# Samples' attention scores moved from TensorE to VectorE, and the last layer norm of half the tokens taken on transposed sums

## The chip, the core and the metric

The kernel runs on one core of a Trainium2 chip. Its five engines are programmed by hand: TensorE (PE) multiplies matrices into PSUM, VectorE (DVE) and ScalarE (ACT) work element by element, GpSimd (POOL) and SyncE (SP) mostly issue DMAs. Each engine runs its own list of instructions strictly in order, and engines wait for one another on semaphores. The metric is the device time of one execution in microseconds (us); lower is better. Before the change it is 2486.84 us, the median of three runs.

## What is computed

One step of a hybrid decoder layer: 16 meta tokens and 512 prompt tokens, and beside them 8 samples of one new token each. The parts that the change touches are the attention of the samples (each keeps 256 of 1025 keys, gathered from a paged cache by index) and the last layer norm. All is float32.

```python
def attend(q, k_sel, v_sel, idx, q_pos):
    qg = q.reshape(B, Q, N_KV_HEADS, GROUP, HEAD_DIM)          # 8 heads, 4 key/value heads, 128 wide
    logits = jnp.einsum('bqkgd,bqnkd->bqkgn', qg, k_sel) * ATTN_SCALE
    dist = q_pos[None, :, None] - idx
    logits = jnp.where(dist >= 0, logits - slopes * dist, -jnp.inf)
    p = jax.nn.softmax(logits, axis=-1)
    return jnp.einsum('bqkgn,bqnkd->bqkgd', p, v_sel).reshape(B, Q, ATTN_WIDTH)

def layer_norm(x, g, b):
    mu = jnp.mean(x, -1, keepdims=True)
    var = jnp.mean(jnp.square(x - mu), -1, keepdims=True)
    return (x - mu) * lax.rsqrt(var + LN_EPS) * g + b

attn_o = attend(q, k_sel, v_sel, idx, pos_s)                   # samples: 8 x 1 x 1024
mix = concatenate([attn_o, hg_o]) @ w_out                      # 2048 x 2048
x = layer_norm(ALPHA * x + mix, ln1_g, ln1_b)
x = layer_norm(ALPHA * x + (silu(x @ wg) * (x @ wu)) @ wd, ln2_g, ln2_b)
```

## The kernel before

Activations lie turned in SBUF: the 128 partitions are 128 features, the columns are tokens (16 meta, 8 samples, 512 prompt tokens). Each float32 product is made of three passes over high and low halves (xh,wh; xl,wh; xh,wl); ACT writes the high half of a weight tile (wh), DVE the low half (wl, the "split"). Weight tiles are loaded by SP into a ring, and a tile's halves are made one to two tiles ahead of PE.

**The stretch called D1 here (824 to 985 us).** It multiplies rows 8 to 15 of the mixing matrix with the recurrence's output: eight weight tiles n = 0 to 7, two products each, written (n,0) and (n,1). A product has eight steps k = 0 to 7 of three pairs of matmuls, and the table `side` names other PE work that is put in front of a step k. In n = 0 to 3 this is the rest of the prompt's attention (`p_turn`, `pv`). In n = 4 to 7 each product carries one sample b = 2(n - 4) + i, on four places: `sg_turn` (k = 0, eight transposes of the gathered keys), `s_scores` (k = 2, slopes times distances, then four matmuls of 257 columns), `sp_turn` (k = 6, transposes of the probabilities) and `s_pv` (k = 7, sixteen matmuls of two columns). ACT's `sample_att` copies the transposed keys from PSUM and takes the exponentials, DVE's `sample_att` takes maximum and normalisation. POOL gathers keys and values of the samples with two indirect DMAs each, alternately, into two buffers each. DVE's `add_mix` adds a product to the residual `sacc`. The next stretch, D2, multiplies rows 0 to 7 of the same matrix with the attention's output, so it starts only when the last sample is in.

```python
side = {0: (lambda b=b: sg_turn(b),), 2: (lambda b=b: s_scores(b),),
        6: (lambda b=b: sp_turn(b),), 7: (lambda b=b: s_pv(b),)}
```

**The last loop (to 2463 us) and the tail.** The last part of the down projection is a loop over products u = 0 to 31. Products 0 to 15 are the 16 feature tiles for the samples and the first 256 prompt tokens (part 0), products 16 to 31 the same tiles for the second 256 tokens (part 1). ACT's `down_high` and DVE's `down_low` make the halves dh and dl of a weight tile, in two buffers; DVE's `take_last` adds a product to `sacc` and then to a running sum (ssum), ACT squares it, and DVE's `square_sum` adds the squares. While part 1 is multiplied, part 0 is normalised (`last_center`, `last_scale` on DVE, `affine` on ACT, at the iterations in `TILES_AT`), turned back by PE to token rows (`y_turn`, in four PSUM banks by turns), copied by ACT (`y_copies`) and stored by SP. Part 1 goes through the same steps after the loop: `last_sums`, a filler called `keep_awake`, 16 tiles of centre, scale and affine, `y_turn(1,q)`, copies, four stores.

Of the kernel before, what the change touches and what calls it, by code (L numbers as in the profile page):

```python
# [145 lines left out]

HIGH = places(split_order([("w", 0), ("xt", 5), ("xt", 6), ("w", 1), ("xt", 7), ("xt", 4), ("w", 2)], (3, 5)), S_E)
# [68 lines left out]
def program(  # L216
# [107 lines left out]
    qpad = at("qpad", [P, NG, NS, NH], F32, R_START + 33408)  # L324
# [109 lines left out]
    sq2 = at("sq2", [P, 2, NT], F32, 25728)  # L434
# [6 lines left out]
    SUMS, SQ, MU, RSTD, LND = (ssum1, ssum2), (sq1, sq2), (mu1, mu2), (rstd1, rstd2), (lnd1, lnd2)  # L441
# [5 lines left out]
    ytok = at("ytok", [P, NB, D], F32, 0)  # L447
# [70 lines left out]
    def y_bank(v):
        return (b6[:, :], b7[:, :], acc[:, 0, 1, :], acc[:, 1, 1, :])[v % 4]

    def y_place(v, q):

        cols = slice(512 * q, 512 * q + 512)
        if v >= 12:
            return ytok[:, y_chunk(v), cols]
        return ytok_s[:, cols] if v % 3 == 2 else ytok_a[:, v % 3, cols]
# [98 lines left out]
    def _(sp):  # L625
# [156 lines left out]
        for s in range(NQD - NQ + NU - 3):  # L782
# [11 lines left out]
        for part in range(2):  # L794
            for q in range(4):
                cols = slice(512 * q, 512 * q + 512)
                sp.wait_ge(sem("y_act"), y_units(part, q)[-1] + 1)
                rows = y_prompt[0, 2 * P * part:2 * P * part + 2 * P, cols].rearrange("(c p) d -> p c d", p=P)
                sp.dma_start(rows, (ytok_a[:, :, cols], ytok[:, 2:4, cols])[part]).then_inc(sem("y_out"), 16)
                if part == 0:  # L800
                    sp.dma_start(y_sample[:, 0, cols], ytok_s[:, cols]).then_inc(sem("y_out"), 16)
# [4 lines left out]
    def _(pool):  # L806
# [112 lines left out]
        for g in range(NG):  # L919
            pool.wait_ge(sem("kv_tok"), 4 * g + 2)  # L920
# [6 lines left out]
        for b in range(NS):  # L927
            for name, dst, src, used in (("keys_in", kgs, cache_k, "sg_turned"), ("gv", vgs, cache_v, "so_done")):
                if b >= 2:
                    pool.wait_ge(sem(used), b - 1)  # L930
                for blk in range(NBLK):
                    pool.indirect_dma_start(dst[:, b % 2, blk, :], None, src[0].rearrange("n s k d -> (n s) (k d)"),
                                            bass.IndirectOffsetOnAxis(ap=grow[:, blk, b:b + 1], axis=0))\
                        .then_inc(sem(f"{name}{b % 2}"), 16)
# [29 lines left out]
    def _(act):  # L964
# [263 lines left out]
        def take(g, j):  # L1228
# [9 lines left out]
            if j >= 2:  # L1238
                if j == 2 and g == 0:
                    act.wait_ge(sem("qpad_clear"), 1)  # L1240
                ch(act.activation(qpad[:, g, :, 2 * g + j - 2], src[:, 0, 0:NS], ACT.Copy, scale=ATTN_SCALE))
# [69 lines left out]
        def sample_att(b):  # L1311
            act.wait_ge(sem("sg_turned"), b + 1)
            act.wait_ge(sem("slog"), b)
            act.activation(kgT[:, :, 2 * P], knew[:, :, b], ACT.Copy)
            act.activation(kgT[:, :, 0:P], b4[:, :].rearrange("p (g k) -> p g k", g=NG), ACT.Copy)
            act.activation(kgT[:, :, P:2 * P], b5[:, :].rearrange("p (g k) -> p g k", g=NG), ACT.Copy).then_inc(sem("sgT"), 1)
            act.wait_ge(sem("sp_step"), 2 * b + 1)
            act.activation(ps[:, :], b6[0:NH, 0:KEEP_S + 1], ACT.Exp, bias=snm[:, 0:1], accum_out=snm[:, 1:2])\
               .then_inc(sem("sexp"), 1)
            act.wait_ge(sem("sp_turned"), b + 1)  # L1320
            act.activation(pTs[:, :], b7[:, 0:16], ACT.Copy).then_inc(sem("spT"), 1)
            act.wait_ge(sem("so_done"), b + 1)
            act.activation(attn_o[:, :, S0 + b], b7[:, 32:32 + NH], ACT.Copy).then_inc(sem("so_out"), 1)

        for n in range(8):
# [17 lines left out]
            else:  # L1343
# [194 lines left out]
        for k in range(KD):  # L1538
            affine(1, k)
            if k % 4 == 1 and k > 4:  # L1540
                y_copies(1, k // 4 - 1)
# [1408 lines left out]
```

## Time and profile before

| | |
|---|---|
| median of three runs | 2486.84 us (2484.83 to 2492.16) |
| the profiled execution | 2491.13 us |
| its span, first to last instruction | 2489.6 us |
| mean granted TensorE clock | 0.993 |
| PE busy | 2432.3 us (98%) |
| DVE busy | 1834.0 us (74%) |
| ACT busy | 1133.6 us (46%) |
| POOL busy | 213.5 us (9%) |
| D1, n = 0 to 3 | 824 to 892 us |
| D1, n = 4 to 7, the samples | 892 to 984.9 us |
| last product of the last loop ends | 2463 us |

The 1.5 us between span and time lie around the instructions. A row of a timeline gives start, duration, engine, line of the code, operation, written tile and read tiles, number of instructions, and in brackets how long the engine had sat idle and what released it. Durations of PE rows overlap a little, so the time of a step is read from the starts of neighbouring rows.

### The profile page before, as it was taken

The page shows a single profiled execution, that of the slowest core. Times are in us where ns is not written, and L with a number is a line of the kernel's source. Part 1 is how long each engine was busy: PE and PEld are TensorE (multiplying, and loading weights), DVE is VectorE, ACT ScalarE, POOL GpSimd, SP SyncE. Part 2 cuts the span into 40 slices and gives each one's busy share as a digit, 9 for nine tenths or more (in the row PEclk, how much of TensorE's full clock was granted, in tenths as well). Part 3 has the DMA queues.
Part 4 walks back from the last instruction along what each step waited for, and adds up shares of the span by engine and source line. Part 5 has one row for each costly group of instructions (what it writes and reads, how often), then busy time and mean ns, then how long its engine had stood idle before and what let it go on. Part 6 is the DMA issues. An engine that isn't in the chain of part 4 may idle for free.

```text
span 2489.6 us, 48191 instructions
## 1 busy us (share of the span) xinstructions
PE 2432.3 (98%) x19793; PEld 2381.1 (96%) x19793; DVE 1834.0 (74%) x2861; ACT 1133.6 (46%) x1942; POOL 213.5 (9%) x261
## 2 busy tenths in 40 slices
PE   6989999999999999999999999999999999999998
PEld 5979999999999988999999999999999999999997
DVE  7157777777767633588888788888877699999676
ACT  5244434343333423264545454444444465555446
POOL 2111111111000121000000000000000000000000
PEclk9999999999999999999999999999999999999998
DMA  5313343433332432432554445444443685666564
GB/s 154 109 52 95 100 113 94 111 103 102 104 94 86 137 110 82 131 120 93 170 164 132 162 141 168 142 155 161 134 136 127 204 285 191 200 214 212 159 173 132
DMA packets 352039, 345.46 MB, mean 139 GB/s; under 512 B 10272, under 2 KB 321936, under 8 KB 351312
## 3 DMA queue, kind: packets, MB, share of 16 engines
q1 hardware_dynamic: 334592, 284.84, 36.8%
q0 software_dynamic: 17264, 58.01, 7.5%
q8 instruction: 135, 2.21, 0.4%
q14 instruction: 48, 0.39, 0.1%
HBM read 288.88 MB, written 53.94 MB: 138 GB/s over the span
## 4 chain that ended last, share of the span: by engine, by line
PE 90%; DVE 4%; ACT 2%; DMA 1%; issue 1%; SPq 0%; POOL 0%; DVEq 0%; ACTq 0%
PE acc L2008 45%; PE acc L1569 30%; PE b L2008 7%; PE b L1553 2%; PE b L1731 1%; PE b L1846 1%; PE b L1902 1%; PE b L1752 1%; PE b L1922 1%; DMA draw<-in_w_down_dram 0%; DMA xtok<-in_x_prompt_dram 0%; PE b L1820 0%; DVE pl L2636 0%; ACT wh L975 0%; PE b L1749 0%
## 5 line engine op out<-in xcount | busy, mean ns | idle before, releaser
L1569 PE MATMUL acc<-xh,wh 128*128 128x260 f32 (+2 forms) x2112 | 446.6, 293 | 2.0 <-DVE xl L2557 2.0
L1403 ACT ACTIVATE ph<-pair 128x1024 fp32r<-128x1024 f32 x252 | 267.5, 1061 | 397.0 <-PE acc L2008 387.3
L1569 PE MATMUL acc<-xl,wh 128*128 128x260 f32 (+2 forms) x2112 | 429.3, 285 | 0.0
L1569 PE MATMUL acc<-xh,wl 128*128 128x260 f32 (+2 forms) x2112 | 428.6, 284 | 0.0
L2636 DVE TENSOR_TENSOR pl<-pair,ph 128x1024 fp32r<-128x1024 f32 x252 | 308.2, 1223 | 109.2 <-ACT ph L1403 107.5
L1569 PEld LDWEIGHTS acc<-xh,wh 128*128 128x128 f32 (+1 forms) x2112 | 328.2, 189 | 13.4 <-issue 9.6
L1569 PEld LDWEIGHTS acc<-xh,wl 128*128 128x128 f32 (+1 forms) x2112 | 327.8, 189 | 0.0
L1569 PEld LDWEIGHTS acc<-xl,wh 128*128 128x128 f32 (+1 forms) x2112 | 327.4, 189 | 0.0
L2008 PE MATMUL acc<-xh,ph 128*128 128x260 f32 x1008 | 287.1, 285 | 5.1 <-DVE pl L2636 5.1
L2008 PE MATMUL acc<-xl,ph 128*128 128x260 f32 x1008 | 286.5, 284 | 0.0
L2008 PE MATMUL acc<-xh,pl 128*128 128x260 f32 x1008 | 286.0, 284 | 0.0
L2008 PE MATMUL acc<-xt,pl 128*128 128x260 f32 x1008 | 285.0, 283 | 0.0
L2008 PE MATMUL acc<-xtl,ph 128*128 128x260 f32 x1008 | 284.9, 283 | 0.0
L2008 PE MATMUL acc<-xt,ph 128*128 128x260 f32 x1008 | 283.8, 282 | 0.5 <-DVE pl L2636 0.5
L2111 DVE TENSOR_TENSOR wl<-raw,wh 128x2048 fp32r<-128x2048 f32 x66 | 151.9, 2301 | 163.5 <-ACT wh L975 148.7
L2008 PEld LDWEIGHTS acc<-xh,ph 128*128 128x128 f32 x1008 | 190.8, 189 | 5.7 <-DVE pl L2636 5.7
L2008 PEld LDWEIGHTS acc<-xh,pl 128*128 128x128 f32 x1008 | 191.7, 190 | 0.0
L2008 PEld LDWEIGHTS acc<-xl,ph 128*128 128x128 f32 x1008 | 191.1, 190 | 0.0
L2008 PEld LDWEIGHTS acc<-xt,ph 128*128 128x128 f32 x1008 | 189.4, 188 | 0.9 <-DVE pl L2636 0.7
L2008 PEld LDWEIGHTS acc<-xt,pl 128*128 128x128 f32 x1008 | 189.7, 188 | 0.0
L2008 PEld LDWEIGHTS acc<-xtl,ph 128*128 128x128 f32 x1008 | 189.3, 188 | 0.0
L975 ACT ACTIVATE wh<-raw 128x2048 fp32r<-128x2048 f32 x67 | 127.9, 1908 | 118.2 <-PE acc L1569 117.8
(519 smaller groups left out, 5630.4 us busy)
## 6 DMA issues: line engine op xcount, KB each, us to landing
raw<-in_w_in_dram SPq DMA_DIRECT2D x52, 1024.0 KB, 5.7
pair<-in_w_gate_dram SPq DMA_DIRECT2D x42, 1024.0 KB, 5.1
pair<-in_w_up_dram SPq DMA_DIRECT2D x42, 1024.0 KB, 5.2
draw<-in_w_down_dram SPq DMA_DIRECT2D x32, 1024.0 KB, 5.4
drow<-in_w_down_dram SPq DMA_DIRECT2D x32, 768.0 KB, 4.9
raw<-in_w_out_dram SPq DMA_DIRECT2D x16, 1024.0 KB, 5.4
t_dram<-thigh POOLq DMA_DIRECT2D x16, 910.0 KB, 5.9
t_dram<-tlow POOLq DMA_DIRECT2D x16, 520.0 KB, 9.5
```

The lines of the kernel that those rows point to most:

```text
L975: act.activation(high_of(s)[:, :], raw[:, s.odd, :], ACT.Copy).then_inc(sem("h_split"), 1)
L1403: act.activation(ring_of(n)[0], weights_of(n), ACT.Copy).then_inc(sem("h_split"), 1)
L1553: return nc.tensor.transpose(out, in_, ident[b:b + k, b:b + k])
L1569: ins = mm(acc[0:rows, t.odd, half, 0:n_], a, b[:, kx0 + k, lo + half * n_:lo + half * n_ + n_], start=(k == 0 and n == 0), stop=(k == kt ...
L1731: last = mm(b7[0:w, P * c + SUB * i:P * c + SUB * i + SUB], et[:, off + c * w:off + c * w + w], qd[:, R0 + P * c + SUB * i:R0 + P * c + SU ...
L1752: last = mm(b5[:, S0 + b:S0 + b + 1], ss[:, b, :], hq[:, S0 + b:S0 + b + 1], start=True, stop=True)
L1846: mm(out, v[:, c, :], pT[:, :, P * c:P * c + P], start=(c == 0), stop=False)
L1902: last = mm(out, qpad[:, g, b, :], kgT[:, g, :], start=False, stop=(g == NG - 1))
L1922: last = mm(out, vgs[:, b % 2, blk, P * g:P * g + P], pTs[:, 8 * blk + 2 * g:8 * blk + 2 * g + 2], start=(blk == 0), stop=(blk == NBLK - 1))
L2008: ins = mm(out, a, b, start=first and n == 0, stop=last and n == 2, skip_group_check=True)
L2111: V.tensor_tensor(low_of(s)[:, 0:n], raw[:, s.odd, 0:n], fr(high_of(s)[:, 0:n]), ALU.subtract)\
L2636: V.tensor_tensor(low_, weights_of(n), fr(high_), ALU.subtract).then_inc(sem("l_split"), 1)
```

## The change

Two parts of the kernel are rewritten.

**The samples' scores.** PE no longer transposes keys or multiplies them. For a sample b, POOL loads its eight query rows from a small table in DRAM to all partitions (`qrow`, 512 KB) and gathers the keys. DVE's `score(b)` multiplies them (qk) and sums over the head's 128 features (sc), for the two blocks of 128 keys. The queries get into DRAM by eight DMAs (`q_dram<-qall`, 1024 elements of 4 bytes each), which POOL issues two at a time in front of the stores of keys and values of a group. Four samples form a batch t: PE's `s_scores(t)` transposes their scores by a product with the identity on top of slopes times distances, and the new token's score (`qnew`) is added in the same bank; soft max, `sp_turn` and the new token's share run once per batch on 32 rows, and `s_pv` stays one per sample. ACT's `sample_probs(t)` sits in its queue until the batch's last `s_pv` is done. Three fills with zero (distS, nsl, ps) stand in `sample_rows`, ahead of D1.

```diff
+SCORE_AT = {2: (0,), 3: (1,), 4: (2, 3), 5: (4, 5), 6: (6, 7), 7: ()}
+SOFT_AT = {5: 0, 7: 1}
...
         for g in range(NG):
+            pool.wait_ge(sem("qkv_in"), 4 * g + 4)
+            for h in range(2 * g, 2 * g + 2):
+                pool.dma_start(q_dram[:, h, :].rearrange("b d -> d b"), qall[:, :, h], allow_slow_non_contiguous=True)\
+                    .then_inc(sem("q_kept"), 16)
             pool.wait_ge(sem("kv_tok"), 4 * g + 2)
             store_rows(g, ktok, k_prompt, k_sample, "k_out")
...
+        def gather_keys(b):
+            if b >= 2:
+                pool.wait_ge(sem("s_mult"), b - 1)
+            pool.dma_start(qrow[:, b % 2, :], q_dram[b].rearrange("h d -> (h d)").unsqueeze(0).to_broadcast([P, NH * HD]))\
...
+        def score(b):
+            dve.wait_ge(sem(f"keys_in{b % 2}"), 16 * (NS // 2) + 16 * (NBLK + 1) * (b // 2 + 1))
+            for blk in range(NBLK):
...
+                ch(V.tensor_tensor(qk[:].rearrange("p (g e) d -> p g e d", e=2), keys,
+                                   qrow[:, b % 2, :].rearrange("p (g e d) -> p g e d", g=NG, e=2), ALU.mult))
+                if blk == NBLK - 1:
+                    dve.sem_inc(sem("s_mult"), 1)
+                V.tensor_reduce(sc[:, b // 4, blk, b % 4, :], qk[:], AX, ALU.add).then_inc(sem("s_scored"), 1)
...
+        sample_side = {
+            (4, 0): {0: (lambda: pv(15),)},
+            (5, 0): {0: (lambda: s_scores(0),)},
+            (5, 1): {0: (lambda: sp_turn(0),), 3: (lambda: s_pv(0),), 4: (lambda: s_pv(1),), 5: (lambda: s_pv(2),),
+                     6: (lambda: s_pv(3),)},
+            (7, 0): {2: (lambda: s_scores(1),), 7: (lambda: sp_turn(1),)},
+            (7, 1): {2: (lambda: s_pv(4),), 3: (lambda: s_pv(5),), 4: (lambda: s_pv(6),), 5: (lambda: s_pv(7),)},
+        }
```

**The last norm of part 1.** The sums of part 1 are turned to token rows before they are normalised: `raw_turn(q)` for four tiles at a time behind products 21, 25 and 29, and the last after the loop. ACT copies them (`raw_copies`), DVE takes the moments of each token row (`raw_stats`, then one aggregation), and after the loop centre, gain, deviation and shift are eight instructions of 128x1024 with gains and shifts that SP loads once to all partitions (2 x 1 MB, in the last loop). The running sums and squares of part 1, `last_sums(1)`, `keep_awake` and `y_turn(1,q)` go. `y_turn` of part 0 now has two PSUM banks instead of four, since the other two pairs hold the raw turns.

```diff
+RAW_TURN_AT = {21: 0, 25: 1, 29: 2}
+RAW_READ_AT = {23: 0, 27: 1, 31: 2}
 Y_TURN_AT = {25: 0, 28: 1, 31: 2}
...
         def y_bank(v):
-            return (b6[:, :], b7[:, :], acc[:, 0, 1, :], acc[:, 1, 1, :])[v % 4]
+            return (b6[:, :], b7[:, :])[v % 2]
...
             for v in y_units(part, q):
-                if v >= 4:
-                    pe.wait_ge(sem("y_act"), v - 3)
+                if v >= 2:
+                    pe.wait_ge(sem("y_act"), COPIED["y", v - 2])
...
             if u in Y_TURN_AT:
                 y_turn(0, Y_TURN_AT[u])
-        last_sums(1)
+            if u in RAW_TURN_AT:
+                raw_turn(RAW_TURN_AT[u], range(4))
+        raw_turn(3, range(3))
+        raw_turn(3, range(3, 4))
         y_turn(0, 3)
-        keep_awake(acc[:, 0, 0, 0:P], 20)
-        for q in range(4):
-            y_turn(1, q)
...
+            for c in range(2):
+                V.scalar_tensor_tensor(out=yraw[c][:, cols], in0=yraw[c][:, cols], scalar=mv2[:, c, 0:1], in1=gains[:, cols],
+                                       op0=ALU.subtract, op1=ALU.mult).then_inc(sem("centered"), 1)
+            dve.wait_ge(sem("ln_rstd"), 5)
+            for c in range(2):
...
+                V.scalar_tensor_tensor(out=yraw[c][:, cols], in0=yraw[c][:, cols], scalar=dev2[:, c:c + 1], in1=shifts[:, cols],
+                                       op0=ALU.mult, op1=ALU.add).then_inc(sem("ln_norm"), 1)
```

How the order on the engines changes is shown at three places. The first is DVE in D1 around tiles n = 4 and 5; wl is a split of a later weight tile, sacc<-sacc,acc is `add_mix`, snm, ps and pnd belong to the soft max. Before:

```order
L2517 TENSOR_TENSOR sacc<-sacc,acc 128x520
L2521 TENSOR_REDUCE snm<-b 8x1
L2522 TENSOR_SCALAR snm<-snm 8x1
L2524 RECIPROCAL snm<-snm 8x1
L2525 TENSOR_SCALAR ps<-ps,snm 8x257
L2526 TENSOR_SCALAR pnd<-ident,ps 8x8
L2111 TENSOR_TENSOR wl<-raw,wh 128x2048
L2517 TENSOR_TENSOR sacc<-sacc,acc 128x520
```

The same place now, from the `add_mix` of (4,0) to that of (5,0):

```order
L2614 TENSOR_TENSOR sacc<-sacc,acc 128x520
L2623 TENSOR_TENSOR qk<-kgs,qrow 128x1024
L2627 TENSOR_REDUCE sc<-qk 128x8
L2623 TENSOR_TENSOR qk<-kgs,qrow 128x1024
L2627 TENSOR_REDUCE sc<-qk 128x8
L2207 TENSOR_TENSOR wl<-raw,wh 128x2048
L2614 TENSOR_TENSOR sacc<-sacc,acc 128x520
L2632 TENSOR_REDUCE snm<-b 32x1
L2633 TENSOR_SCALAR snm<-snm 32x1
L2623 TENSOR_TENSOR qk<-kgs,qrow 128x1024
L2627 TENSOR_REDUCE sc<-qk 128x8
L2623 TENSOR_TENSOR qk<-kgs,qrow 128x1024
```

Two scores stand where one soft max of eight rows stood: that of sample 3 in front of the split, that of sample 4 between the two halves of the first batch's soft max.

The second place is POOL at the end of the stores and the gathers behind them (kgs keys, vgs values). Before:

```order
L917 DMA out_dram<-v1tok 8x128
L932 DMA kgs<-in_cache_k_dram,grow 128x512 x2
L932 DMA vgs<-in_cache_v_dram,grow 128x512 x2
L932 DMA kgs<-in_cache_k_dram,grow 128x512 x2
L932 DMA vgs<-in_cache_v_dram,grow 128x512 x2
```

Now:

```order
L961 DMA out_dram<-v1tok 8x128
L981 DMA qrow<-q_dram 128x1024
L984 DMA kgs<-in_cache_k_dram,grow 128x512 x2
L981 DMA qrow<-q_dram 128x1024
L984 DMA kgs<-in_cache_k_dram,grow 128x512 x2
L993 DMA vgs<-in_cache_v_dram,grow 128x512 x4
L981 DMA qrow<-q_dram 128x1024
L984 DMA kgs<-in_cache_k_dram,grow 128x512 x2
L993 DMA vgs<-in_cache_v_dram,grow 128x512 x2
```

Each sample's keys have a load of query rows in front of them, and the values of samples 0 and 1 stand behind the keys of both.

The third place is PE behind the last product of the loop (sacc is what is turned). Before:

```order
L1553 MATMUL acc<-ident,sacc 128x128 x8
L1553 MATMUL b<-ident,sacc 8x128 x4
L1973 MATMUL b<-ssum_218,ones 128x256 x2
L1553 MATMUL b<-ident,sacc 128x128 x4
L1553 MATMUL acc<-ident,sacc 128x128 x4
L1553 MATMUL acc<-ident,sacc 8x128 x4
L1581 MATMUL acc<-ones,ident 128x128 x20
L1553 MATMUL b<-ident,sacc 128x128 x8
L1553 MATMUL acc<-ident,sacc 128x128 x8
L1553 MATMUL b<-ident,sacc 128x128 x8
L1553 MATMUL acc<-ident,sacc 128x128 x8
```

Now:

```order
L1629 MATMUL b<-ident,sacc 128x128 x8
L1629 MATMUL b<-ident,sacc 8x128 x4
L1629 MATMUL b<-ident,sacc 128x128 x16
L1629 MATMUL b<-ident,sacc 8x128 x4
```

The four turns of part 1 and what stood in front of them are gone from the end; the last eight raw turns and the last turn of part 0 are what is left.

## Rows read from the trace of the kernel before

**Rows 1.** The page: busy us of each engine, share of the span, instructions.

```profile
PE 2432.3 (98%) x19793; PEld 2381.1 (96%) x19793; DVE 1834.0 (74%) x2861; ACT 1133.6 (46%) x1942; POOL 213.5 (9%) x261
```

**Rows 2.** Busy by stretch: us, then PE, PEld, DVE, ACT, POOL (count), PEclk, DMA.

```profile
892.00:903.40 11.40, 11.40 (x86) 9.40 (x85) 4.52 (x8) 2.50 (x8) 2.54 (x3) 1.00 0.44 139
903.40:914.80 11.40, 11.40 (x87) 9.47 (x86) 1.27 (x5) 2.48 (x8) 3.82 (x5) 1.00 0.34 93
```

**Rows 3.** PE by line and shape, 892 to 983 us: busy us, mean ns, idle.

```profile
L1902 PE MATMUL b<-kgT,qpad 128*8 128x257 f32 x64 | 15.2, 380 | 0.0
L1922 PE MATMUL b<-pTs,vgs 128*128 128x2 f32 x128 | 14.7, 246 | 0.0
L1553 PE MATMUL b<-ident,kgs 128*128 128x128 f32 x64 | 8.3, 272 | 0.0
```

**Rows 4.** PE's timeline, last sample and start of D2.

```profile
971.89 1.03 PE L1553 MATMUL b<-ident,kgs 128*128 128x128 f32 x8
...
974.29 0.59 PE L1900 MATMUL b<-distS,nsl 8*8 8x257 f32 x2
...
977.00 0.40 PE L1569 MATMUL acc<-xl,wh 128*128 128x260 f32 x2
...
979.38 0.40 PE L1569 MATMUL acc<-xh,wl 128*128 128x260 f32 x2
...
981.01 1.84 PE L1922 MATMUL b<-pTs,vgs 128*128 128x2 f32 x16
984.86 0.80 PE L1569 MATMUL acc<-xh,wh 128*128 128x260 f32 x2 [2.01 <-DVE xl L2557]
...
987.98 0.40 PE L1569 MATMUL acc<-xl,wh 128*128 128x260 f32 x2
```

**Rows 5.** DVE's timeline in D1, n = 2 to 4.

```profile
875.00 2.29 DVE L2111 TENSOR_TENSOR wl<-raw,wh 128x2048 fp32r<-128x2048 f32 x1 [5.53 <-ACT wh L975]
...
881.71 1.25 DVE L2453 TENSOR_REDUCE nmx<-lg 128x2 f32<-128x1056 f32 x1
...
891.65 2.29 DVE L2111 TENSOR_TENSOR wl<-raw,wh 128x2048 fp32r<-128x2048 f32 x1 [5.17 <-ACT wh L975]
```

**Rows 6.** DVE's shapes nearest to added ones: min/median/max ns, first and last start.

```profile
L2636 DVE TENSOR_TENSOR pl<-pair,ph x252: 1212/1225/1228, 1130.6 to 1991.9; 128x1024 fp32r<-128x1024 f32 x126
...
L2128 DVE BATCH_NORM_STATS2 bn<-xtok x16: 624/675/696, 8.3 to 18.9; 128x6 f32<-128x512 f32 x16
```

**Rows 7.** POOL's timeline: first gathers, one of them beside a split.

```profile
857.64 0.95 POOL L932 DMA_INDIRECT vgs<-in_cache_v_dram,grow  x1 [0.30 <-issue]
858.90 2.94 POOL L932 DMA_INDIRECT vgs<-in_cache_v_dram,grow  x1 [0.30 <-issue]
```

**Rows 8.** DMA issues of the page: count, median us from issue to landing.

```profile
kgs<-in_cache_k_dram,grow POOLq DMA_INDIRECT x16, 3.8
```

**Rows 9.** ACT's timeline: the copy that waits for the stores of keys and values.

```profile
843.47 4.32 ACT L1339 ACTIVATE sacc<-xh 128x520 f32<-128x520 f32 x8
```

**Rows 10.** PE's timeline: a wait for DVE in the last loop.

```profile
2404.29 0.38 PE L2008 MATMUL acc<-xh,dh 128*128 128x256 f32 x1 [1.57 <-DVE dl L2851]
...
2405.33 0.28 PE L2008 MATMUL acc<-xh,dl 128*128 128x256 f32 x1
```

**Rows 11.** Timeline of PE and ACT behind product 25 of the last loop.

```profile
2434.60 1.04 PE L1553 MATMUL b<-ident,sacc 128*128 128x128 f32 x8
...
2435.47 0.60 PE L1553 MATMUL acc<-ident,sacc 128*8 128x128 f32 x4
2435.58 1.47 ACT L1502 ACTIVATE dh<-drow 128x1536 fp32r<-128x1536 f32 x1
...
2437.45 1.06 ACT L1523 ACTIVATE ytok_a<-b 128x512 f32<-128x512 f32 x2
```

**Rows 12.** Timeline of the tail: PE behind the last product, ACT's last copy.

```profile
2463.08 1.04 PE L1553 MATMUL acc<-ident,sacc 128*128 128x128 f32 x8
...
2485.84 0.60 ACT L1523 ACTIVATE ytok<-acc 128x512 f32<-128x512 f32 x1 [0.26 <-PE acc L1553]
```

More of the change, by code:

```diff
@@ L1238, in take @@
             if j >= 2:
[L1239 to L1241 removed]
+                ch(act.activation(qall[:, :, 2 * g + j - 2], src[:, 0, 0:NS], ACT.Copy, scale=ATTN_SCALE))
             ch(act.activation(cut(dst), src, ACT.Copy))
@@ L1535, in _ @@
                 y_copies(0, Y_TURN_AT[u - 2])
-        y_copies(0, 3)
-        scale_of(3, PART[1])
[L1538 to L1541, printed above, removed]
-        y_copies(1, 3)
+            if u in RAW_READ_AT:
+                raw_copies(RAW_READ_AT[u])
+        raw_copies(3)
+        act.wait_ge(sem("ln_moments"), 5)
+        ch(act.activation(dev2[:, :], mv2[:, :, 1], ACT.Ln, bias=LN_EPS))
+        act.activation(dev2[:, :], dev2[:, :], ACT.Exp, scale=-0.5).then_inc(sem("ln_rstd"), 1)
+        y_copies(0, 3)
     @block.tensor
@@ L1905, in sp_turn @@
-        def sp_turn(b):
-            pe.wait_ge(sem("sp_step"), 2 * b + 2)
-            pe.wait_ge(sem("so_out"), b) if b >= 1 else pe.wait_ge(sem("pv_out"), 16)
-            for blk in range(NBLK):
-                last = turn(b7[:, 8 * blk:8 * blk + 8], ps[:, P * blk:P * blk + P])
-            last.then_inc(sem("sp_turned"), 1)
-            if b == NS - 1:
-                mm(b6[:, 0:NH * NS], ones[0:NH, :], pnd[:].rearrange("k h b -> k (h b)"), start=True, stop=True)\
-                    .then_inc(sem("new_spread"), 1)
@@ new lines, in sp_turn @@
+        def sp_turn(t):
+            pe.wait_ge(sem("sp_step"), 2 * t + 2)
+            if t == 0:
+                pe.wait_ge(sem("pv_out"), 16)
+            else:
+                pe.wait_ge(sem("spT"), 1)
+            for blk in range(NBLK):
+                last = turn(b7[:, P * blk:P * blk + P], ps[:, P * blk:P * blk + P])
+            last.then_inc(sem("sp_turned"), 1)
+            mm(b5[:, 4 * NH * t:4 * NH * t + 4 * NH], ones[:], pnd[:, t, :], start=True, stop=True).then_inc(sem("new_spread"), 1)
@@ L1943, in _ @@
                 else:
[L1944 to L1948 removed]
+                    side = sample_side.get((n, i), {})
                 product(At(S_D1 + n), At(T_D1 + 2 * n + i), 8, 256, i, X, side, kx0=8)
@@ L1985, in y_turn, with raw_turn @@
                 last.then_inc(sem("y_turned"), 1)
+        def raw_turn(q, tiles):
+            pe.wait_ge(sem("s_done"), 2 * KD + 4 * q + tiles[-1] + 1)
+            if q == 1:
+                pe.wait_ge(sem("ln_moments"), 4)
+            if q >= 2:
+                pe.wait_ge(sem("y_act"), COPIED["raw", q - 2, 1])
+            for c in range(2):
+                lo = R0 + 2 * P + P * c
+                for k in tiles:
+                    last = turn(raw_bank(q, c)[:, P * k:P * k + P], sacc[:, 4 * q + k, lo:lo + P])
+                if tiles[-1] == 3:
+                    last.then_inc(sem("y_turned"), 1)
         def ln_sums(n):
```

308 lines of the change are left out of this document (196 added, 112 removed).

## The prediction, made before the changed kernel ran

> **What bounds the kernel now.** I read the busy times first: PE works 98% of the span [rows 1], so what counts is what PE executes and what PE waits for. Then the stretches: in the sample part of D1 a sample takes 11.40 us, PE is busy in all of it at full clock, DVE alternately for 4.52 and 1.27 us [rows 2]. Of these 11.40 us the weight product itself is small: from 977.00 to 979.38 lie ten pairs of matmuls, 0.238 us each [rows 4], and a product has 24 pairs, 5.72 us. The remaining 5.68 us per sample are the samples' own work on PE, 45.4 us for eight. By line it is the scores against turned keys (15.2 us), the two-column products with the values (14.7 us), the turning of the keys (8.3 us) [rows 3], and slopes and turned probabilities. So work taken from PE here shortens the kernel, as long as DVE, which takes it over, keeps up. The third reading is the tail: the last product ends at 2463.08 and ACT's last copy at 2486.44 [rows 12], against a span of 2489.6. These 26.5 us have hardly any product work in them; they are a chain of centre, scale, affine, turn, copy and store.
>
> **The samples' scores, work.** PE loses 45.4 us. What it gets: `s_scores` twice, 0.59 us for the pair of instructions with slopes [rows 4], two turns at about 0.1 us each (eight in 1.03 us [rows 4]) and one column, 0.9 in all; `sp_turn` with the new token's share twice, some 0.65; `s_pv` still eight times, 16 instructions in 1.84 to 1.95 us [rows 4], 1.93. Together 18.5 us. On work alone PE gains 26.9 us.
>
> **The samples' scores, waits.** DVE gets `score(b)`: two products of 128x1024 at 1.22 us [rows 6] and two reductions of the same size, nearest a reduction of 1056 elements in 1.25 us [rows 5], so 1.22; with the hand-over some 5.04 us per sample, 40 us for eight. That is more than PE's products leave at some places, so I walked the order. Scores 0 and 1 stand ahead of the two splits that waited 5.53 and 5.17 us for ACT [rows 5]; they fit there and cost nothing (with 0.26 us for `qnew` the first slot is full; if they did not fit, each excess would push a split that is due more than a tile later). After the split that begins at 891.65 [rows 5] DVE reaches score 2 at 894.5, `add_mix`, score 3 from 900.2 to 905.25. PE begins (4,0) at 892.1, ends (4,1) at 903.6 and needs score 3 for `s_scores(0)`: wait 1.7 us. (5,0) then ends at 911.9. The first batch's normalisation stands on DVE behind the split, `add_mix`, the maximum and score 4 and ends at 914.9, so `sp_turn(0)` waits 3.0 us. (5,1) with four `s_pv` ends at 929.0. ACT meanwhile sits in `sample_probs(0)` until the fourth `s_pv`; behind it in ACT's queue is the high half of tile 7 only, and behind that DVE's split (931.0 to 933.3) and scores 6 and 7, which end at 939.0 and 944.7. (6,0) and (6,1) run without samples and end at 940.5, (7,0) reaches `s_scores(1)` at 941.9: wait 2.8 us. `sp_turn(1)` finds its normalisation done. (7,1) ends at 964.1. D2 has no wait there, since the last `s_pv` has two and a half steps of product behind it. So D2 starts at 964.1 instead of 984.86 [rows 4]: -20.8 us. In work and waits that is 26.9 gained, 7.5 of new waits, and the 2.01 us wait of D2 [rows 4] mostly gone.
>
> **The samples' scores, side costs.** Three fills in `sample_rows` lie in DVE's queue ahead of an attention block on which PE waits already: +0.7 us. The clock: after the wait of 2.01 us the next seven pairs took 3.12 us instead of 1.67 [rows 4], the lower of the two levels, about 1.2 us lost beside the usual restart; after the wait of 1.57 us eight instructions took 1.04 us, full speed [rows 10]. My three waits (1.7, 3.0, 2.8) may each cost that, 0 to 3.5 us; the one at D2 goes, -1.2. I take two of three, net +1.2. The stretch (7,1) has four `s_pv` of two columns close together; before, such work at up to 2 us at a time ran at full clock [rows 2]; 0 to 5.8 us if it did not (24 pairs at half speed), taken as 0. Transfers: keys 3, 4 wait until sample b - 2's last product is read, then three issues (3.7 us) and a landing of 3.8 us [rows 8]; keys 3 land about 899, wanted at 900.2, keys 4 about 907.8, wanted at 909. That is a margin of one us, so 0 to 3, taken as +0.8. The load of query rows is not in the trace; its nearest row is the gather of keys, as large and to as many partitions, 3.8 us [rows 8]. The table of queries is stored 1024 elements at a time on POOL, ahead of the last group's key and value stores, for which ACT's copy at 843.47 waits [rows 9]. That is two more issues of about 0.95 us [rows 7] and landings unknown; the stores were issued some 30 us ahead of that copy, so I take 0, at most +3. Sum: -20.8 + 0.7 + 1.2 + 0.8 = **-18.1 us**, from -22 (no loss of clock, no late keys) to -8.
>
> **The last norm, in the loop.** Three raw turns of eight, 0.87 us each by the row before the next turn (2434.60 to 2435.47 [rows 11]): +2.6. The turns of part 0 have only two banks now. The third unit at u = 25 needs the copy of the first, which ACT makes in iteration 27, behind `down_high` and `affine`, both released by the same product: before, that copy ran from 2437.45, 2.85 us after the turn began [rows 11]; without ACT's square it comes some 0.35 us sooner, and half of the 1.06 us for two copies is over 3.0 us after product 25. PE has 0.87 us of turns until then, and waits about 1.8. The same at u = 28. +3.6, and 0 to 2.4 of clock, taken as 0.6. The wait of 1.57 us for DVE at u = 19 [rows 10] loses a sum and a square's sum on DVE, half of 0.7 to 0.9: -0.7 at most, taken as -0.5. SP loads 2 MB of gains between weight tiles; a tile's load lands 5 us ahead of its use, so this is hidden; if not, up to +3. Loop: **+6.3**.
>
> **The last norm, the tail.** From the last product's end at T: the last units of `y_turn(0,2)` until T + 1.8 (one copy in between), the raw turns until T + 2.6, statistics of two 512-wide rows at 0.67 us [rows 6] and two aggregations until 4.6, eight instructions of 128x1024 with two operands, nearest 1.22 us [rows 6], until 14.2. The last store needs what it needed before: 2486.44 [rows 12] to the end of the span, 3.2 us. Together T + 17.4 instead of T + 26.5: **-9.1** (to -10 if the eight take 1.13; to -6 if a store with rows of 4 KB takes as long as two). Second part: -2.8 us.
>
> **Rivals.** *Keys come late.* The trace shows POOL's gather of 0.95 us take 2.94 us when DVE's split (858.73 to 861.02) ran beside it [rows 7]; the split reads two operands, and so does the product in `score`. POOL then pays up to 1.2 us at each of three issues per sample, the margin of one us is gone, and every score from 3 on is late by 1 to 2 us. Five to eight us: about 2471. The Trainium skill, "SBUF — State Buffer", section "Who interferes with whom", says that a VectorE instruction with two SBUF inputs contends with a GpSimd instruction that reads SBUF; the row of 2.94 us agrees, and by that rule this rival would be the forecast. I leave it second because the reductions, half of DVE's score time, leave the gathers gaps in which three issues of 0.95 fit.
>
> *The clock stays low.* The three waits and the short products in (5,1) and (7,1) lie close; if the lower level holds through a good part of these stretches, 25 to 40 pairs cost 0.24 us more each, 6 to 10 us: about 2473. For it: seven slow pairs after 2.01 us [rows 4]. Against: PEclk 1.00 in stretches with just as many two-column products [rows 2].
>
> *Only one part pays.* The two new waits of `y_turn`, with clock, and the raw turns cost as much as the tail saves: 2486.8 - 18.1 = 2469, within my range.
>
> *Slower than before.* The load of query rows reads the same 4 KB for all 128 partitions, from a table written by 4-byte pieces, and no row shows such a read. If it lands after 20 us instead of 3.8, two buffers give a pace of (3.7 + 20)/2 = 11.9 us per sample from sample 2 on, 6.6 more than my walk, 40 us for six, less the 7.5 us of waits already in it and some of what the products wait for anyway: about +30 on PE, so +9 in all, 2496. It decides from a landing of about 15 us. For it: nothing but the missing row. Against: gathers of 512 KB land in 3.8 us [rows 8].
>
> *The change doesn't do what it says* would mean that PE keeps its work; the order shows the turns and 257-column products gone from D1, so I give this nothing of its own.
>
> **How the numbers follow.** -18.1 - 2.8 = -20.9 us. The profiled execution (2491.13) would be about 2470; the same difference from the median, 2486.84, gives 2466. Chances: forecast with its bounds 0.63; late keys 0.14; low clock 0.09; only one part pays 0.04; slower by the query load 0.05; a cost I don't see that eats most of the gain 0.05 (a fifth of it slower than before). The range takes the best sum (-22 and -4, some 2461, with 2 us for the scatter of the median, 2459) and the two rivals above (to 2477). A measurement can tell about 0.3%, 7.5 us, from no change: faster 0.90, within 0.04, slower 0.06.
>
> **What would show it right or wrong.** In the changed profile D2's first product should start 17 to 21 us earlier than 984.86; PE should have three waits of 1.5 to 3 us in D1, released by DVE's scores (twice) and its normalisation (once), and two of about 1.8 us released by ACT's copies behind products 25 and 28. DVE's qk should take 1.2 us with no DMA named before scores 2 to 7; if keys_in ends the waits, the first rival is true, and qrow's landing tells it from the slower one. From the last product to the end there should be 17 to 18 us. It is wrong if D1's slow intervals are many, or if the span behind the last product stays over 22 us.

## The result and the profile after

The changed kernel takes 2517.94 us (median of four runs, 2513.95 to 2529.07) against 2486.37 for the kernel before (four runs, 2484.83 to 2492.16). The ratio is 1.0121, with a 95% interval from 1.0100 to 1.0142. It is 31.6 us slower, where 20.9 us less was forecast. The profiled execution has a span of 2518.7 us against 2489.6.

The page of the changed kernel, busy times first, then its chain of work by engine and by line:

```profile
PE 2419.4 (96%) x19611; PEld 2382.3 (95%) x19611; DVE 1855.5 (74%) x2817; ACT 1105.9 (44%) x1862; POOL 228.5 (9%) x277
...
PE 84%; DVE 5%; DMA 4%; ACT 3%; issue 1%; POOL 1%; another core or an unknown queue 0%; SPq 0%; DVEq 0%; ACTq 0%
PE acc L2104 45%; PE acc L1645 26%; PE b L2104 7%; DMA out_dram<-ktok 2%; PE b L1629 1%; DMA out_dram<-v1tok 1%; PE b L1807 1%; PE b L2001 1%; PE b L1828 1%; ACT wh L1048 1%; DVE qk L2623 0%; DMA draw<-in_w_down_dram 0%; DVE sc L2627 0%; DVE wl L2207 0%; PE b L1922 0%
```

PE's busy time fell by 13 us [rows 1] and the span still grew by 29. Lines to which the argument had given no time stand in the chain now: the stores of keys and values (`out_dram<-ktok`, `out_dram<-v1tok`). Followed in order of time, the chain shows them three times (start, duration, what):

```profile
713.34 29.49 DMA out_dram<-ktok
...
788.72 27.89 DMA out_dram<-ktok
...
866.68 22.40 DMA out_dram<-v1tok
```

Before, a store of keys landed 2.6 us after its issue; the two here take 29.5 and 27.9 us. The window from 786 to 816 us in the list of DMA issues (KB each, us to landing), first after, then before:

```profile
raw<-in_w_out_dram SPq DMA_DIRECT2D x1, 1024.0 KB, 19.4
```

```profile
raw<-in_w_out_dram SPq DMA_DIRECT2D x1, 1024.0 KB, 5.6
out_dram<-ktok POOLq DMA_DIRECT2D x1, 256.0 KB, 2.6
```

So it is not the one queue alone: a weight tile loaded by SP lands after 19.4 us instead of 5.6. What was issued just ahead are two stores of the query table, and POOL is done with issuing them in 1.84 us (timeline of POOL):

```profile
785.61 1.84 POOL L966 DMA_DIRECT2D q_dram<-qall  x2 [69.90 <-ACTq L1315]
787.44 0.76 POOL L959 DMA_DIRECT2D out_dram<-ktok  x1
```

Who waits for that: ACT must not overwrite `ktok` before the group's store is out, nor copy the residual (the row of 843.47 in [rows 9]) before the last one is. ACT's timeline after, then PE's:

```profile
742.92 0.60 ACT L1325 ACTIVATE ktok<-b 128x512 f32<-128x512 f32 x1 [10.01 <-DMA out_dram<-ktok]
...
816.69 0.60 ACT L1325 ACTIVATE ktok<-b 128x512 f32<-128x512 f32 x1 [10.75 <-DMA out_dram<-ktok]
...
889.15 4.33 ACT L1408 ACTIVATE sacc<-xh 128x520 f32<-128x520 f32 x8 [5.51 <-DMA out_dram<-v1tok]
```

```profile
743.66 0.45 PE L1629 MATMUL b<-ident,k0T 128*128 128x128 f32 x1 [8.76 <-ACT ktok L1325]
...
817.43 0.45 PE L1629 MATMUL b<-ident,k1T 128*128 128x128 f32 x1 [9.85 <-ACT ktok L1325]
...
855.82 1.31 PE L1629 MATMUL b<-ident,lg 128*128 128x128 f32 x10 [0.78 <-DVE lg L2557]
...
880.09 1.22 PE L1922 MATMUL b<-pT,v1tok 128*128 128x256 f32 x2 [5.48 <-ACT pTm L1344]
...
899.60 1.54 PE L1629 MATMUL b<-ident,lg 128*128 128x128 f32 x6 [6.99 <-DVE lg L2557]
...
951.06 0.62 PE L1969 MATMUL b<-distS,nsl 128*32 128x257 f32 x2 [1.62 <-DVE sc L2627]
...
960.25 0.44 PE L1629 MATMUL b<-ident,ps 128*128 128x128 f32 x2 [2.16 <-DVE pnd L2640]
962.89 1.84 PE L2001 MATMUL b<-pTs,vgs 128*128 128x2 f32 x16
965.39 2.86 PE L2001 MATMUL b<-pTs,vgs 128*128 128x2 f32 x16
969.55 3.41 PE L2001 MATMUL b<-pTs,vgs 128*128 128x2 f32 x16
974.27 3.41 PE L2001 MATMUL b<-pTs,vgs 128*128 128x2 f32 x16
...
994.81 0.62 PE L1969 MATMUL b<-distS,nsl 128*32 128x257 f32 x2 [0.22 <-DVE sc L2627]
```

The row of 855.82 is D1's first turn of probabilities; it began at 823.35 before. The kernel is therefore 32.5 us late before D1 begins: 18.6 us are the two waits for ACT's copy of `ktok`; the rest (late weights and the clock behind those waits may both be in it) I have not split. In D1 come the waits of 5.48 us and, behind ACT's late copy of the residual, of 6.99 us (1.87 there before). Then the samples behave as forecast: waits of 1.62, 2.16 and 0.22 us for DVE.

The last rows show a second loss. The sixteen two-column matmuls of a sample take 1.84 us, as in [rows 4], for the first sample of this batch only (for the first two of the second batch); from the third sample on they take 3.41. The stretches in the view by windows (us, PE, PEld, DVE, ACT, POOL, PEclk, DMA share, GB/s):

```profile
965.00:970.00 5.00, 5.00 (x30) 5.00 (x29) 1.31 (x2) 0.00 (x0) 3.43 (x4) 0.60 0.59 175
970.00:975.00 5.00, 5.00 (x25) 5.00 (x25) 0.00 (x0) 0.00 (x0) 3.78 (x4) 0.50 0.74 216
975.00:980.00 5.00, 5.00 (x24) 5.00 (x25) 0.00 (x0) 0.92 (x2) 2.70 (x3) 0.50 0.53 151
980.00:985.00 5.00, 5.00 (x32) 5.00 (x31) 3.77 (x3) 1.19 (x1) 0.14 (x1) 0.70 0.38 101
```

PE is busy all the time and the granted clock is 0.50, 1.2 instead of 2.4 GHz. Each window's length times (1 - PEclk) gives what it lost: 8.5 us here, 6.5 us in the same way behind 1005 us with the second batch, 15 together. D2 starts at 1019.45, 34.6 us later than before [rows 4].

The tail, DVE's timeline from the last product on:

```profile
2501.56 0.42 DVE L2987 TENSOR_TENSOR sacc<-sacc,acc 128x256 f32<-128x256 f32 x1 [1.03 <-PE acc L2104]
...
2504.05 1.30 DVE L3034 BATCH_NORM_STATS2 bn<-b 128x6 f32<-128x512 f32 x2 [2.07 <-PE b L1629]
2505.38 0.39 DVE L3055 BATCH_NORM_AGGREGATE mv<-bn 128x2 f32<-128x24 f32 x2
2505.92 2.48 DVE L3064 SCALAR_TENSOR_TENSOR yraw<-yraw,mv,gains 128x1024 f32<-128x1024 f32 x2 [0.15 <-DVE mv L3055]
```

From the last addition to the end of the span are 17.1 us, where 17.4 from the last product were forecast.

### The profile page after: what moved, and what is told of

Its sections match the earlier page's. It is cut to its first block, busy times and chain, and to the rows that moved or that the text cites. A ratio compares the mean times of both kernels' runs of the same rounds, so it can differ in the third digit from the quotient of the medians.

```text
span 2518.7 us, 47684 instructions
## 1 busy us (share of the span) xinstructions
PE 2419.4 (96%) x19611; PEld 2382.3 (95%) x19611; DVE 1855.5 (74%) x2817; ACT 1105.9 (44%) x1862; POOL 228.5 (9%) x277
## 4 chain that ended last, share of the span: by engine, by line
PE 84%; DVE 5%; DMA 4%; ACT 3%; issue 1%; POOL 1%; another core or an unknown queue 0%; SPq 0%; DVEq 0%; ACTq 0%
PE acc L2104 45%; PE acc L1645 26%; PE b L2104 7%; DMA out_dram<-ktok 2%; PE b L1629 1%; DMA out_dram<-v1tok 1%; PE b L1807 1%; PE b L2001 1%; PE b L1828 1%; ACT wh L1048 1%; DVE qk L2623 0%; DMA draw<-in_w_down_dram 0%; DVE sc L2627 0%; DVE wl L2207 0%; PE b L1922 0%
## 5 line engine op out<-in xcount | busy, mean ns | idle before, releaser
L1645 PE MATMUL acc<-xh,wl 128*128 128x260 f32 (+2 forms) x2112 | 434.0, 287 | 2.2 <-issue 2.2
L1645 PE MATMUL acc<-xl,wh 128*128 128x260 f32 (+2 forms) x2112 | 435.1, 288 | 0.0
L1645 PEld LDWEIGHTS acc<-xh,wh 128*128 128x128 f32 (+1 forms) x2112 | 334.3, 192 | 10.3 <-issue 8.7
L1645 PEld LDWEIGHTS acc<-xh,wl 128*128 128x128 f32 (+1 forms) x2112 | 333.3, 192 | 1.9 <-issue 1.9
L1645 PEld LDWEIGHTS acc<-xl,wh 128*128 128x128 f32 (+1 forms) x2112 | 333.2, 192 | 0.6 <-issue 0.6
```

Source lines behind the costliest of these rows:

```text
L1645: ins = mm(acc[0:rows, t.odd, half, 0:n_], a, b[:, kx0 + k, lo + half * n_:lo + half * n_ + n_], start=(k == 0 and n == 0), stop=(k == kt ...
```

## The experiments

Two theories for the 32 us ahead of D1. The first: the stores of the query table are slow because they consist of 1024 pieces of 4 bytes each, and while those are in flight whatever shares the DMA engines is slow too. The rival: it is the place, two more DMAs with a wait in front of each group's stores in POOL's queue, whatever they carry. Beside it stands the question whether the forecast of the two parts was right without them.

**e1_rows: the whole change, with the table stored in rows.** PE turns all queries once (64 rows of 128), ACT copies them, and POOL stores them in one DMA with rows of 512 bytes. All else is as in the changed kernel.

```diff
-                pool.dma_start(q_dram[:, h, :].rearrange("b d -> d b"), qall[:, :, h], allow_slow_non_contiguous=True)\
-                    .then_inc(sem("q_kept"), 16)
...
+        pool.dma_start(q_dram[:, :, :].rearrange("b h d -> (b h) d"), qTs[:, :]).then_inc(sem("q_kept"), 16)
...
+            turn(b7[0:NS * NH, 2 * P:3 * P], qall[:, :, :].rearrange("p b h -> p (b h)")).then_inc(sem("kv_turned"), 1)
```

> The changed kernel with one thing replaced: the eight stores of the query table in 4-byte pieces (8 x 1024) go; instead TensorE turns all queries once (one transpose in D1, product (0,1)), ScalarE copies them, and GpSimd stores them with one DMA of 64 rows of 512 bytes, behind the last key and value store. Everything else is as in the changed kernel. Theory P (the pieces): in the changed kernel the two stores per group keep the key and value stores behind them from landing for some 30 us, which costs 32.5 us ahead of D1 and a wait of 7.0 us in D1; without them D1 begins near 823.5 us as before the change, the wait of 7.0 us is gone, and the time is about 2518 - 40 = 2478 us. The slow clock behind the close value products (about 14.6 us in two places by the changed kernel's timeline) stays. Theory W (not the pieces but what else was added to GpSimd's queue or to D1): the time stays within 10 us of 2518.

Measured: 2471.61 us, ratio to the kernel before 0.9922 (0.9892 to 0.9951), span 2470.0. That is 46 us below the changed kernel, and somewhat below what this run was expected to give. D1 begins at 822.53, the stores of keys land after 2.6 us, and PE waits for DVE at the three places of the walk. PE's timeline of this kernel:

```profile
902.94 0.62 PE L1971 MATMUL b<-distS,nsl 128*32 128x257 f32 x2 [1.57 <-DVE sc L2635]
912.12 0.44 PE L1631 MATMUL b<-ident,ps 128*128 128x128 f32 x2 [2.16 <-DVE pnd L2648]
914.78 1.84 PE L2003 MATMUL b<-pTs,vgs 128*128 128x2 f32 x16
...
943.99 0.62 PE L1971 MATMUL b<-distS,nsl 128*32 128x257 f32 x2 [0.71 <-DVE sc L2635]
```

and two of its windows (same columns as above):

```profile
903.40:914.80 11.40, 9.24 (x78) 9.02 (x77) 11.05 (x14) 0.78 (x3) 4.68 (x5) 1.00 0.80 255
...
926.30:930.00 3.70, 3.70 (x18) 3.70 (x19) 0.00 (x0) 1.75 (x2) 2.73 (x3) 0.50 0.69 200
```

The clock is full through the waits and falls only behind them, among the products with the values. By all windows of the two stretches, 11.9 us are lost that way. Beside DVE's products some of POOL's gathers took 1.4 to 1.5 us, and beside the splits 1.9 to 2.2, where 0.95 is usual. That is what the first rival of the prediction had, but DVE waited for no keys.

**e2_before_pieces: the kernel before with the pieces alone.** Eight stores with the same shape are added to the old kernel at the same place; nothing reads them.

```diff
+                pool.dma_start(q_dram[:, h, :].rearrange("b d -> d b"), qpad[:, g, :, h], allow_slow_non_contiguous=True)\
+                    .then_inc(sem("out_ki"), 16)
```

> The kernel before with one thing added: the eight stores of queries in 4-byte pieces (1024 each, two per group, in front of the key and value stores, behind the same wait for the group's queries). Nothing reads the table. Theory P: 35 to 42 us slower than before, 2521 to 2528 us, with ScalarE's copies of keys waiting about 10 us twice for the earlier store, and D1 beginning near 855 us. Theory W: within 3 us of 2486.

Measured: 2543.95 us (median of two runs, 2539.93 and 2547.97), ratio 1.0215 (1.0173 to 1.0258). The loss is there with nothing else changed, and larger than expected. The chain of this kernel and its list of waits (us in total, times, longest):

```profile
786.48 31.10 DMA out_dram<-ktok
```

```profile
ACT ktok L1260 <- DMA out_dram<-ktok: 22.0, 2, 11.8
```

D1 begins 31.6 us late, as in the changed kernel. The further 18 us arise in D1. ACT copies the residual at 888.65 behind a wait of 8.47 us, and behind that copy PE waits 9.82 us where it waited 1.87 before. By the start of the samples' part 13 of the 18 us are lost. The old kernel's gathers of keys sit behind the same copy (POOL waits 27.33 us and starts at 894.58), but no wait of PE names them; the last 5 us are lost to the clock among the samples, to which the second study comes back.

**e3_before_runs: as many bytes at the same place, in pieces of 32 bytes.** Each of the two stores of a group writes 128 runs of eight numbers.

```diff
+                pool.dma_start(qp_dram[g, :, NS * h:NS * h + NS], qpad[:, g, h, :]).then_inc(sem("out_ki"), 16)
```

> The kernel before with eight stores of the same 4 KB each from the same tile at the same place and behind the same wait, but as 128 runs of 32 bytes instead of 1024 pieces of 4 bytes. Theory P (the number of pieces): an eighth of the delay, which the slack of about 19 us in front of each copy covers, so within 3 us of 2486. If it is the wait or the place in GpSimd's queue: as slow as the run with pieces, above 2515.

Measured: 2488.18 us, ratio 0.9995 (0.9981 to 1.0009). Wait and place cost nothing, so the rival falls. This kernel differs from e2_before_pieces in the size of a piece and in the number of pieces, which calls for one more run.

**e7_pieces32: as many pieces as in e2_before_pieces, but of 32 bytes.** 1024 pieces per store, eight times the bytes.

```diff
+                pool.dma_start(qp_dram[g, h].rearrange("b p e -> p b e"), qpad[:, g, :, :]).then_inc(sem("out_ki"), 16)
```

> The kernel before with eight stores of 1024 separate pieces each, as in e2_before_pieces, at the same place and behind the same wait, but of 32 bytes a piece instead of 4 (32 KB each; nothing reads them). If the number of pieces sets the time, as slow as e2_before_pieces, about 2540 us. If the size of the piece does (4 bytes), near the kernel before, 2486 to 2495 us: a store of 1024 pieces of 512 bytes lands in 3.9 us in the trace of before.

Measured: 2489.74 us in one run, beside 2488.48 for the kernel before. The issues between 700 and 870 us, first of this kernel, then of e3_before_runs:

```profile
qp_dram<-qpad POOLq DMA_DIRECT2D x6, 32.0 KB, 3.9
```

```profile
qp_dram<-qpad POOLq DMA_DIRECT2D x6, 4.0 KB, 2.0
```

1024 pieces of 32 bytes land in 3.9 us (median of six stores). That the count is the same fits POOL's time for issuing a store: 0.93 us here and in e2_before_pieces, 0.55 in e3_before_runs. So it is not the count alone that costs; single words of 4 bytes do. Whether reading single words out of SBUF or writing them to DRAM is the slow side, no run tells. Weight loads of SP in the window of 786 to 816 us agree: 20.2 us in e2_before_pieces, 5.4 to 5.6 in e1_rows, e3_before_runs and here.

**e4_norm_only: the last norm alone, on the kernel before.**

```diff
+RAW_TURN_AT = {21: 0, 25: 1, 29: 2}
+RAW_READ_AT = {23: 0, 27: 1, 31: 2}
...
-        return (b6[:, :], b7[:, :], acc[:, 0, 1, :], acc[:, 1, 1, :])[v % 4]
+        return (b6[:, :], b7[:, :])[v % 2]
```

> The kernel before with only the second part of the change, the last norm of the second token half on turned sums; the samples' attention is that of before. By the changed kernel's trace the time from the start of D2 to the end shrinks by 5.5 us, of which the tail gives 9.1 and the loop takes 3.7 back (two waits of about 1.8 us for ScalarE's copies, three raw turns): 2480 to 2484 us. My prediction had -2.8, so 2483.6. If the tail's gain came from the shift in time and not from the part itself: 2486.

Measured: 2486.92 us (ten runs), ratio 0.9989 (0.9975 to 1.0003); alone it can't be told from no change. Its trace against that of e3_before_runs (both start D2 at 981.5): DVE's last addition, first here, then there:

```profile
2465.26 0.42 DVE L2920 TENSOR_TENSOR sacc<-sacc,acc 128x256 f32<-128x256 f32 x1 [1.02 <-PE acc L2066]
```

```profile
2460.03 0.42 DVE L2867 TENSOR_TENSOR sacc<-sacc,acc 128x256 f32<-128x256 f32 x1 [2.25 <-PE acc L2013]
```

The loop is 5.2 us longer; from there to the end of the span (2482.4 and 2486.4) it is 17.1 instead of 26.4 us. Net -4.0 us. That compares one execution of each, and the one of e4_norm_only is the fastest of its ten; by the medians (2486.92 and 2488.18) it is -1.3 us.

The second study is on the clock. The theory: it falls because four samples' products with the values stand one step apart; its rival: the waits ahead of them, or ACT's place in the order. To set the products apart, ACT's copy of the batch's outputs and DVE's second soft max have to move first; e8_order makes that move alone.

**e8_order: e1_rows with that order, products where they were.**

```diff
+            if n == 7:
+                sample_out(0)
             split(At(S_D1 + n + 1))
...
+            if n == 7:
+                soft_max(1)
+                soft_norm(1)
```

> The changed kernel with the query table stored in rows (as in e1_rows), and ScalarE no longer held until the fourth value product: the copy of a batch's output stands one or two weight tiles later in its queue, and VectorE takes the second batch's soft max ahead of the split of D2's first tile. The value products stay where the changed kernel has them, four in neighbouring steps. Theory C (the clock): e1_rows' trace shows the granted clock at 0.50 behind the second or third value product of each group of four, 4.9 us lost at the first group and 6.6 us at the second; this order leaves them, so at most 2 us are gained (the 0.7 us wait for the second batch's scores): 2469 to 2472 us. Theory H (ScalarE's hold is what costs): most of the 11.5 us go, about 2460.

Measured: 2471.19 us, ratio 0.9927 (0.9913 to 0.9941), PEclk 0.50 between 920 and 930. No difference from e1_rows, so ACT's place in the order is not the cause.

**e5_spread: the products three to seven steps apart.** The scores and turned probabilities of the second batch move ahead too, to steps 0 and 3 of (7,0).

```diff
-            (5, 1): {0: (lambda: sp_turn(0),), 3: (lambda: s_pv(0),), 4: (lambda: s_pv(1),), 5: (lambda: s_pv(2),),
-                     6: (lambda: s_pv(3),)},
+            (5, 1): {0: (lambda: sp_turn(0),), 6: (lambda: s_pv(0),)},
+            (6, 0): {4: (lambda: s_pv(1),)},
+            (6, 1): {1: (lambda: s_pv(2),), 6: (lambda: s_pv(3),)},
...
```

> The same kernel as e8_order, and the value products set apart: one in product (5,1), one in (6,0), two in (6,1), one in (7,0) and three in (7,1), three to five steps between them, and the second batch's scores at the start of (7,0). Theory C: the granted clock stays at 1.00 through D1, and 9 to 12 us go against e8_order: 2458 to 2462 us, about 28 us below the kernel before. Theory H: no difference from e8_order beyond 2 us.

Measured: 2460.01 us, ratio 0.9878 (0.9863 to 0.9893), 11 us below e8_order. Windows and PE's timeline:

```profile
900.00:920.00 20.00, 16.30 (x136) 15.66 (x135) 16.90 (x19) 2.96 (x5) 8.39 (x9) 1.00 0.66 217
920.00:940.00 20.00, 20.00 (x171) 19.64 (x170) 14.14 (x15) 4.33 (x5) 8.62 (x8) 1.00 0.58 181
940.00:960.00 20.00, 18.80 (x162) 18.60 (x162) 6.88 (x11) 3.87 (x9) 0.00 (x0) 1.00 0.17 54
```

```profile
912.18 0.44 PE L1637 MATMUL b<-ident,ps 128*128 128x128 f32 x2 [2.19 <-DVE pnd L2653]
...
942.31 1.84 PE L2007 MATMUL b<-pTs,vgs 128*128 128x2 f32 x16
946.25 1.84 PE L2007 MATMUL b<-pTs,vgs 128*128 128x2 f32 x16
```

The two waits of the first batch are as in e8_order (1.50 and 2.19 us) and the clock is 1.00 throughout; every sample's products take 1.84 us. In the first batch nothing but the spacing differs from e8_order, so here the spacing decides and not the waits. At the start of D2 PE now waits 1.20 us for DVE.

Products set apart don't make a full clock certain, though. In e2_before_pieces PE has the order of the kernel before, with 11.4 us or more from one sample's products to the next. Among its samples PE is busy, and the clock still falls three times (windows, same columns):

```profile
948.00:952.00 4.00, 4.00 (x24) 4.00 (x24) 0.00 (x0) 1.06 (x4) 2.70 (x3) 0.60 0.46 120
...
996.00:1000.00 4.00, 4.00 (x22) 3.56 (x20) 0.00 (x0) 1.18 (x3) 2.98 (x4) 0.63 0.52 141
...
1020.00:1024.00 4.00, 4.00 (x24) 3.86 (x23) 0.00 (x0) 1.18 (x3) 0.00 (x0) 0.64 0.01 4
```

Each time it fell within half a microsecond of the end of a sample's products; some 5 us were lost in all. In the same order the clock stayed at 1.00 from 892 to 976 us in the kernel before, e3_before_runs, e4_norm_only and e7_pieces32. What made the difference, no run shows.

**e6_banks: a third bank for the turns of part 0.** The 8-row unit of `y_turn` goes to a bank that is free at that moment, so no unit waits for the copy of the one before.

```diff
-        return (b6[:, :], b7[:, :])[v % 2]
+        if v % 3 < 2:
+            return (b6[:, :], b7[:, :])[v % 3]
+        return (acc[:, 0, 1, :], b4[:, :], acc[:, 0, 1, :], acc[:, 1, 1, :])[v // 3]
```

> e5_spread, and the third unit of each turn of part 0 in the last loop is put in a PSUM bank that is free at that time (one of those of the raw turns) instead of the bank of the first unit. By my prediction's step PE's two waits of 1.8 us behind products 25 and 28 go, and some 0.6 us after product 31: 3.6 to 5 us less than e5_spread, 2454 to 2458 us. Rival: the waits only move (to the raw turns, which now wait for the copy of that unit), and the time stays within 1 us of e5_spread.

Measured: 2455.33 us, ratio 0.9859 (0.9844 to 0.9874), 5 us below e5_spread. PE's waits from 2300 us on, of e5_spread, then of e6_banks:

```profile
PE b L1637 <- ACT ytok_a L1598: 5.8, 4, 1.9
PE acc L2117 <- DVE dl L2996: 0.9, 1, 0.9
```

```profile
PE acc L2121 <- DVE dl L3000: 0.9, 1, 0.9
```

The clock falls once among its samples, to 0.66 between 905 and 910 us, behind a wait of 1.72 us. This is the best version: 33 us below the kernel before, 63 us below the changed one.

## Why the prediction was wrong

**The step that failed: the store of the query table.** In the side costs it stood with "0, at most +3", because the stores were issued 30 us ahead of the copy that waits. That priced two issues on POOL and left the landing as something that a lead of 30 us hides. The stores of keys behind them landed after 27.9 and 29.5 us, and the term had no row of pieces of 4 bytes under it, so its upper end was a guess. The lead was looked up for the last group alone, too: for the groups before it, ACT's next copy of `ktok` waits for the store of the last one, and there PE lost 18.6 us. And the cost did not stay in POOL's queue: SP's weight loads went from 5.6 to 19.4 us. By e1_rows against the changed kernel (spans 2470.0 and 2518.7) the pieces cost 48.7 us: 33.3 ahead of D1 (855.82 against 822.53), 17.0 in D1 (163.6 against 146.7 us from its first turn to D2), and -1.6 behind it. Of the 17.0, 5.5 are the wait at 880.09, 5.1 the longer wait at 899.60, some 2 the clock behind it (0.55 from 900 to 905), and 3.1 a larger loss of clock at the products; 1.3 are not placed.

The rival that ended slower named the same table, but at the other end: it feared reading it. The load of query rows landed in 4.1 to 5.4 us. The slow part was writing it.

The Trainium skill, "DMA: Bandwidth & Descriptors", section "Rules for kernel authors", says of a strided last dimension: "Lowers to one descriptor per element. Rearrange so the last dim is contiguous instead". The advice is what e1_rows does, and it is worth 46 us; the count of descriptors alone does not explain it, since e7_pieces32 moves 1024 pieces per store in 3.9 us. The same section of the Trainium skill says that DMAs of different issuing engines run on the same 16 DMA engines; the 19.4 us of SP's weight load agree.

**The second step: the clock in (5,1) and (7,1).** The term was "0 to 5.8 us if it did not", "taken as 0", for (7,1) alone. It cost 11.9 us in e1_rows (5.1 in the first batch, 6.8 in the second) and 15 in the changed kernel: both batches lost clock, and the short products ran slower too (3.41 us for 1.84), where the bound counted 24 pairs of one product. The row that spoke for 0 showed one sample's products per product [rows 2]; four of them one step apart were not in the trace, so it did not show "just as many". The rival with a low clock had 6 to 10 us and put part of it down to the waits; in e1_rows the waits had no share in it.

**What was right.** The work taken from PE and the walk: in e1_rows PE waits 1.57, 2.16 and 0.71 us for DVE where 1.7, 3.0 and 2.8 were given, none of them lowered the clock there (1.2 us net were taken for that; in e6_banks one did), and no score waited for keys. Without the loss of clock D1 is shorter by 26 us (e5_spread: 135.3 against 161.5 us before), more than the 20.8 of the walk; 2.6 us of the difference are shorter waits (1.50, 2.19 and, at D2, 1.20 us for 7.5), the rest I have not placed. The tail gave -9.2 us for -9.1 and the loop +5.2 for +6.3. In e4_norm_only the loop's two waits for ACT's copies, behind products 25 and 28, are 1.81 us each, as given, and the clock lost nothing there; two more such waits, 2.2 us together, lie behind the last product. e1_rows has 2471.6 us and lies in the range, but by luck in part: 11.9 us of clock were taken as 0, and waits, walk and side costs were put 6 to 11 us too high (by its median it is 5.6 us above the forecast; by the spans it saves 19.6 of 20.9 us).

## What to carry to other kernels

A DMA that writes a transposed view element by element is priced as landing time and as load on the engines that it shares, not as its issue; here a turn on PE and one store in rows, which landed in 1.8 us, cost next to nothing beside it. A term without a row near it keeps a wide upper end, and every place that waits for the same queue is looked up, not the last alone. Batching small-column matmuls puts them next to one another; set apart among full products, they ran at full clock here in all kernels but one.

## What the runs showed of the hardware

- Two stores of 1024 pieces of 4 bytes hold the store behind them for 22 to 31 us (changed kernel and e2_before_pieces); stores of 1024 pieces of 32 bytes, with eight times the bytes, land in 3.9 us each (e7_pieces32).
- In both kernels with the small pieces ACT stands still five times for 6.5 to 10.7 us, and several times for 2 to 5 us, with no releaser that the profile can name; no other kernel here has such a wait. In the changed kernel it ends at 879.35 and causes the wait of 5.48 us on PE. In the DMA view of 865 to 880 us the queue that carries instructions shows one packet (columns: packets, MB, share of 16 engines):

```profile
q8 instruction: 1, 0.02, 6.1%
```

  6.1% of 16 engines for 15 us are 14.6 us for one packet; in the window 786 to 816 such a packet took 0.2%. The window from 865 to 880 us of e2_before_pieces, which has such a wait too, shows 5.6%; around the other three long waits no packet took so long. That instructions came late is a possible reading, but no run tested it.
- With four groups of sixteen two-column matmuls that begin 2.5 us apart the clock fell to 0.50 from the second or third on, in both batches of three kernels (the changed one, e1_rows, e8_order). In e5_spread and e6_banks, where they begin 3.9 to 8.5 us apart, it stayed at 1.00 through them; in e2_before_pieces, with 11.4 us and more from one to the next, it fell three times, to 0.60 to 0.64 in windows of 4 us.
- A short wait of PE does not settle the clock: behind 2.16 us (e1_rows) and 2.19 us (e5_spread) it stayed at 1.00, behind 1.72 us (e6_banks, 905 to 910) it was 0.66.
